# Attention iterations of a hybrid transformer layer: fillers placed by a written order in place of an even spread

**Profiler page.** How to read it: one execution, slowest core, us unless ns; L and a number is a source line. 1 busy time by engine, 2 the same in 40 slices (tenths; PEclk the granted TensorE clock), 3 DMA queues, 4 the chain that set the end, 5 groups by cost and what they waited for, 6 DMA issues and landing times.

```text
span 1783.0 us, 30584 instructions; the slowest of 8 cores (1777.8 to 1783.0 us)
## 1 busy us (share of the span) xinstructions
PE 1672.6 (94%) x12138; PEld 814.4 (46%) x12138; DVE 885.3 (50%) x1531; ACT 826.3 (46%) x1402; POOL 56.0 (3%) x70
## 2 busy tenths in 40 slices
PE   5897889999999999987999999999999999999999
PEld 2443444445544444444444444444444444444444
DVE  1377888988877777775332222232222222223222
ACT  2467888888888888876330411203212022130110
POOL 0210000000000000010100000000000000000000
PEclk9898999999999999998999999999999999999999
DMA  9964445443245222269752203122032220311101
GB/s 285 294 163 125 113 124 146 134 125 108 87 106 126 87 87 75 68 135 179 154 114 83 71 23 126 30 83 71 13 119 45 74 83 13 118 42 42 60 1 71
DMA packets 113534, 178.31 MB, mean 100 GB/s; under 512 B 58225, under 2 KB 75249, under 8 KB 113394
## 3 DMA queue, kind: packets, MB, share of 16 engines
q1 hardware_dynamic: 96562, 156.64, 28.4%
q0 software_dynamic: 16832, 19.73, 7.8%
HBM read 149.40 MB, written 33.55 MB: 103 GB/s over the span
## 4 chain that ended last, share of the span: by engine, by line
PE 61%; DVE 16%; ACT 10%; issue 8%; DMA 4%; DVEq 0%; ACTq 0%; SPq 0%
PE p_po L1021 17%; PE p_pss L999 17%; PE p_pss L993 17%; ACT t_P L1233 4%; DVE t_P L1342 3%; PE p_fb L831 2%; DMA t_stage<-w_mod 2%; PE p_fb L786 2%; PE p_pss L740 2%; DVE t_qk_bf L1310 2%; DVE t_xnT L1276 1%; PE p_po L938 1%; ACT t_sq L1084 1%; DVE t_T L1292 1%; DMA t_xres<-x 1%
## 5 line engine op out<-in xcount | busy, mean ns | idle before, releaser
L1246 ACT ACTIVATE t_sg<-p_pss 128x512 f32<-128x512 f32 x176 | 105.4, 599 | 695.9 <-PE p_pss L993 676.3
L1233 ACT ACTIVATE t_P<-p_pss 128x1024 bf16<-128x1024 f32 x378 | 376.6, 1017 | 79.9 <-PE p_pss L911 59.6
L1595 DVE TENSOR_TENSOR t_actT<-p_pss,t_sg 128x512 bf16<-128x512 f32 x176 | 121.7, 692 | 432.2 <-PE p_pss L999 371.3
L999 PE MATMUL p_pss<-t_xn2T,t_wu 128*128 128x512 bf16 x1408 | 332.6, 379 | 0.0
L993 PE MATMUL p_pss<-t_xn2T,t_wg 128*128 128x512 bf16 x1408 | 332.6, 379 | 0.0
L1021 PE MATMUL p_po<-t_wd,t_actT 128*128 128x512 bf16 x1408 | 305.2, 379 | 0.0
L786 PE MATMUL p_fb<-t_w_in_bf,t_xnT 128*128 128x512 bf16 (+1 forms) x1168 | 266.6, 362 | 8.0 <-DVE t_xnT L1276 6.4
L999 PEld LDWEIGHTS p_pss<-t_xn2T,t_wu 128*128 128x128 bf16 x1408 | 137.8, 98 | 166.1
L1021 PEld LDWEIGHTS p_po<-t_wd,t_actT 128*128 128x128 bf16 x1408 | 137.7, 98 | 166.2
L993 PEld LDWEIGHTS p_pss<-t_xn2T,t_wg 128*128 128x128 bf16 x1408 | 137.5, 98 | 165.0 <-issue 0.6
L1609 DVE TENSOR_TENSOR t_tmp<-p_po,t_g_bc 128x512 f32<-128x512 f32 x64 | 44.3, 692 | 219.0 <-PE p_po L1021 219.0
(11 more groups left out here) (160 smaller groups left out, 1415.5 us busy)
## 6 DMA issues: line engine op xcount, KB each, us to landing
t_stage<-w_mod SPq DMA_DIRECT2D x24, 1024.0 KB, 9.8
t_xt<-x SPq DMA_DIRECT2D x32, 512.0 KB, 4.9
t_xres<-x SPq DMA_DIRECT2D x32, 512.0 KB, 3.3
xs_scratch<-t_xres SPq DMA_DIRECT2D x32, 512.0 KB, 3.6
t_xin<-xs_scratch SPq DMA_DIRECT2D x32, 512.0 KB, 4.4
t_xrs<-xs_scratch SPq DMA_DIRECT2D x32, 512.0 KB, 3.3
out<-t_xrs SPq DMA_DIRECT2D x32, 512.0 KB, 2.6
t_wf<-w_in SPq DMA_DIRECT2D x8, 640.0 KB, 16.3
```

The lines of the kernel that those rows point to most:

```text
L999: mm = e.matmul(pu[J % 2], wu[g][:, k, jj * 128:(jj + 1) * 128], xn2T[blk % 2][:, k, :], start=(k == 0), stop=(k == 7))
L1233: act.on(e.activation(P[:, G % RP, :], pss[G % 2][:], AF.Exp), s_S, G + 1).then_inc(s_P, 1)
L1246: act.on(e.activation(sg[:], pg[J % 2], AF.Silu), s_pg, J + 1).then_inc(s_sg, 1)
L1595: dve.on(e.tensor_tensor(actT[:, j, :], pu[J % 2], sg[:], ALU.mult), s_pu, J + 1).then_inc(s_hid, 1)
```

**Timings so far.**

| quantity | value |
|---|---|
| time, median of 3 runs | 1789.47 us (1787.43 to 1896.37) |
| the profiled execution: its own time | 1784.59 us |
| its span on the slowest core, core 7 | 1783.0 us |
| spans of the 8 cores | 1777.8 to 1783.0 us |
| TensorE busy, its matmuls | 1672.6 us, 94% of the span |
| VectorE busy | 885.3 us, 50% |
| ScalarE busy | 826.3 us, 46% |
| PE matmul time of the FFN (lines 993, 999, 1021) | 332.6 + 332.6 + 305.2 us |
| chain that ended last | PE 61%, DVE 16%, ACT 10%, issue 8%, DMA 4% |

**Reference program.**

```python
h = modulate(rms_norm(x, norm1_g), sh1, sc1)          # latents; the context likewise
q_a, k_a, v_a, q_b, k_b, v_b = split(h @ w_in)        # 2304 columns
# group A: 8 query heads on 2 key heads, |i-j| <= 128, QK-norm, axial rotary, sink logit
# group B: 8 heads, 8 x 16 window on the 64-wide grid, QK-norm, learned relative bias
# latent queries of both also attend to all 256 context keys, in the same softmax
p = softmax(concat([s_local, s_ctx, sink]));  o = p_local @ v + p_ctx @ v_ctx
x = x + g1 * (concat([rms_norm(o_a), rms_norm(o_b)]) @ w_out)
h2 = modulate(rms_norm(x, norm2_g), sh2, sc2)
x = x + g2 * ((silu(h2 @ w_gate) * (h2 @ w_up)) @ w_down)   # hidden width 2816
```

**Change tried.**

`Pace`, the generators `between` and the table `VALUES` go. TensorE, ScalarE and VectorE get four written orders each: `fill` for iterations 0 to 5, `even` and `odd` for 6 to 33, `closing` for 34 to 37. The same operations are issued on the same tiles with the same buffers (6 of `P`, 2 of `pss`, 2 alternating PSUM banks for the rest); their places in the three streams differ, and so do the turns of the banks. A chunk and an output projection are called by halves (4 of 8 matmuls), and the square of a chunk on ScalarE is an operation of its own. The second half of `out_projection(m, 1)` and the values of the B tiles 1 to 4 move into the next iteration. `slot(n, kind, which)` gives the slot of that tile, or nothing where the tile does not exist.

```diff
-class Pace: ...
-def _value_steps(): ...
+def slot(n, kind, which):
+    return (SLOT[n, kind, which],) if (n, kind, which) in SLOT else ()
...
 # TensorE; S = scores, V = values; every S and V stands in "for G in slot(...)"
-                    for s in range(total):
-                        scores(G0[n] + s)
-                        for G in VALUES.get((n, s), ()):
-                            values(G)
-                        filler.step()
-                    filler.rest()
+            def even(it):
+                S(n, "A", "c0"); S(n, "A", "c1")
+                out_projection(m - 1, 1, 1)
+                chunk(x, 0, 0); chunk(x, 0, 1)
+                V(n - 1, "B", 1); S(n, "A", -1); S(n, "A", 0); V(n - 1, "B", 2)
+                chunk(x, 1, 0)
+                V(n - 1, "B", 3); V(n - 1, "B", 4)
+                chunk(x, 2, 0)
+                S(n, "A", 1); S(n, "B", "c0")
+                chunk(x, 2, 1)
+                V(n, "A", "c0"); query_transposes(x - 1)
+                S(n, "B", "c1"); V(n, "A", "c1")
+                chunk(x, 3, 0); V(n, "A", -1); chunk(x, 3, 1)
+                V(n, "A", 0); V(n, "A", 1); S(n, "B", 0); S(n, "B", 1)
+                merge_transposes(m)
+                chunk(x, 4, 0); chunk(x, 4, 1)
+                V(n, "B", "c0"); key_transposes(x - 1); V(n, "B", "c1")
+                S(n, "B", 2); S(n, "B", 3)
+                out_projection(m, 0, 0); V(n, "B", 0)
+                out_projection(m, 0, 1); out_projection(m, 1, 0)
+                S(n, "B", 4)
+            def odd(it): ...
+            def closing(it): ...
...
 # ScalarE
-                        act.on(e.activation(P[...], pss[...], AF.Exp), ...)
-                        fill.step()
+            def even(it):
+                exp A c0, A c1; x_square(x + 2); take_chunk(x, 0); exp A -1, A 0
+                take_chunk(x, 1); square_chunk(x, 0); square_chunk(x, 1); exp A 1
+                o_square_b(m); take_chunk(x, 2); roots1(...); exp B c0, B c1
+                take_chunk(x, 3); square_chunk(x, 2); exp B 0, B 1
+                take_chunk(x, 4); square_chunk(x, 3); o_square_a(n); exp B 2, B 3
+                roots2(it); exp B 4
...
 # VectorE
+            def even(it):
+                head_scale(x - 1); mask(n - 1, B 2); residual(m - 1, 1)
+                mask(n - 1, B 3), (n - 1, B 4); merge_half(n - 1, 0)
+                mask(n, A -1); divide_b(m); accumulate(it + 8)   # it < 20
+                rope(x); mask(n, A 1); merge_half(m, 1); take_queries(x - 1)
+                x_norm(x + 2); divide_a(n); take_mT(m); mask(n, B 0); rope_add(x)
+                take_keys(x - 1); head_sums(x); mask(n, B 1)
+                residual(m, 0); mask(n, B 2), (n, B 3)
```

The `+` lines above are the diff's calls, several to a line. In `odd` the values of B 2 to 4 of the tile before stand together behind the scores A 0, and VectorE also has `modulate_xnT`. In `closing` (TensorE):

```diff
+                S(n, "A", "c0"); out_projection(m - 1, 0, 0); V(n - 1, "B", 0)
+                out_projection(m - 1, 0, 1); out_projection(m - 1, 1, 0)
+                V(n - 1, "B", 1); S(n, "A", "c1"); S(n, "A", -1)
+                out_projection(m - 1, 1, 1)
+                S(n, "A", 0); V(n - 1, "B", 2); V(n - 1, "B", 3); S(n, "A", 1); V(n - 1, "B", 4)
+                xn2_transposes(x - NX)
+                S(n, "B", "c0"); S(n, "B", "c1"); V(n, "A", "c0"); V(n, "A", "c1"); S(n, "B", 0)
+                V(n, "A", -1); S(n, "B", 1); V(n, "A", 0); V(n, "A", 1)
+                V(n, "B", "c0"); V(n, "B", "c1"); S(n, "B", 2)
+                merge_transposes(m); S(n, "B", 3); S(n, "B", 4)
```

More of the change, by code:

```diff
@@ L75, in free @@
         return instruction if before is None else self.on(instruction, before[0], before[1])
[L78 to L92, removed]
 class Banks:
@@ new lines, in fill @@
+    def fill(x):
+        if x >= 2:
+            uses.append(("chunk", x, 0))
+        uses.append(("chunk", x, 1))
+        if x >= 2:
+            uses.append(("chunk", x, 2))
+        uses.append(("chunk", x, 3))
+        if x >= 3:
+            uses.append(("queries", x - 1))
+        if x >= 1:
+            uses.append(("keys", x - 1))
+        uses.append(("chunk", x, 4))
+        if x % 2:
+            uses.extend([("xnT", (x + 1) // 2, 0), ("xnT", (x + 1) // 2, 1)])
+    def even(it):
+        x, m, n = it, it - LAG - 1, it - LAG
+        uses.append(("chunk", x, 0))
+        uses.append(("chunk", x, 1))
+        uses.append(("chunk", x, 2))
+        uses.append(("queries", x - 1))
+        uses.append(("chunk", x, 3))
+        if it >= LAG + 2:
+            uses.append(("mT", m))
+        uses.append(("chunk", x, 4))
+        uses.append(("keys", x - 1))
+        if it >= LAG + 2:
+            uses.append(("out", m, 0))
+            uses.append(("out", m, 1))
@@ new lines, in odd, with closing @@
+    def odd(it):
+        x, m, n = it, it - LAG - 1, it - LAG
+        uses.append(("chunk", x, 0))
+        uses.append(("chunk", x, 1))
+        uses.append(("chunk", x, 2))
+        uses.append(("queries", x - 1))
+        uses.append(("chunk", x, 3))
+        uses.append(("mT", m))
+        uses.append(("chunk", x, 4))
+        uses.append(("keys", x - 1))
+        uses.append(("out", m, 0))
+        uses.append(("out", m, 1))
+    def closing(it):
+        x, m, n = it, it - LAG - 1, it - LAG
+        if it >= NX + 1:
+            uses.append(("out", m - 1, 0))
+            uses.append(("out", m - 1, 1))
+        uses.append(("xn2T", x - NX))
+        if it == NX:
+            uses.append(("queries", x - 1))
+            uses.append(("keys", x - 1))
+        uses.append(("mT", m))
+        if it == 37:
+            uses.append(("out", m, 0))
+            uses.append(("out", m, 1))
@@ L270, in _bank_turns @@
+    for it in range(LAST):
+        if it < LAG:
+            fill(it)
+            early = len(uses)
+        elif it >= NX:
+            closing(it)
+        elif it % 2:
+            odd(it)
+        else:
+            even(it)
     uses += [("mT", NT - 1), ("out", NT - 1, 0), ("out", NT - 1, 1)]
     uses += [("xn2T", t) for t in range(4, 8)]
-    early = uses.index(("chunk", LAG, 0))
     return {u: i % 6 if i < early else i % 2 for i, u in enumerate(uses)}
@@ L776, in xn_transposes, with chunk @@
                 tr.then_inc(s_T, 1)
-            def chunk(x, c):
+            def chunk(x, c, half):
                 width = 256 if c == 1 else 512
                 c0 = (1280, 0, 1792, 256, 768)[c]
[L781 to L784, removed]
+                bank, before = banks6[TURN["chunk", x, c]], None
+                if half == 0:
+                    bank, before = banks.take(("chunk", x, c), s_eC, c_count(x, c))
+                    pe.wait_ge(s_eT0, x // 2 + 1)
+                    pe.wait_ge(s_eT1, x // 2 + 1)
+                for k in range(8) if c == 1 else range(4 * half, 4 * half + 4):
                     pe.wait_ge((s_castq if c in (0, 2) else s_castk)[k], 1)
@@ L789, in chunk @@
                         pe.free(mm, before)
[L790 to L793, removed]
+                if c == 1 or half == 1:
+                    mm.then_inc(s_C, 1)
             def query_transposes(x):
@@ L846, in xn2_transposes @@
                 tr.then_inc(s_tr2, 1)
[L848 to L898, removed]
@@ new lines, in fill @@
+            def fill(x):
+                if x >= 2:
+                    chunk(x, 0, 0)
+                    chunk(x, 0, 1)
+                chunk(x, 1, 0)
+                if x >= 2:
+                    chunk(x, 2, 0)
+                    chunk(x, 2, 1)
+                chunk(x, 3, 0)
+                chunk(x, 3, 1)
+                if x >= 3:
+                    query_transposes(x - 1)
+                if x >= 1:
+                    key_transposes(x - 1)
+                chunk(x, 4, 0)
+                chunk(x, 4, 1)
+                if x % 2:
+                    xn_transposes((x + 1) // 2, 0)
+                    xn_transposes((x + 1) // 2, 1)
+                for q in {1: (8,), 2: (9,), 3: (10, 11)}.get(x, ()):
+                    pe.wait_ge(s_srep, 1)
+                    pe.wait_ge(s_row, 1)
+                    slab(q, pss[0], srep)
@@ L982, in pe_program @@
-            for s in range(3):
-                for G in VALUES.get((NT, s), ()):
-                    values(G)
+            def even(it):
+                x, m, n = it, it - LAG - 1, it - LAG
+                for G in slot(n, "A", "c0"):
+                    scores(G)
+                for G in slot(n, "A", "c1"):
+                    scores(G)
+                if it >= LAG + 2:
+                    out_projection(m - 1, 1, 1)
+                chunk(x, 0, 0)
+                chunk(x, 0, 1)
+                for G in slot(n - 1, "B", 1):
+                    values(G)
+                for G in slot(n, "A", -1):
+                    scores(G)
+                for G in slot(n, "A", 0):
+                    scores(G)
+                for G in slot(n - 1, "B", 2):
+                    values(G)
+                chunk(x, 1, 0)
+                for G in slot(n - 1, "B", 3):
+                    values(G)
+                for G in slot(n - 1, "B", 4):
+                    values(G)
```

(279 more changed lines are left out.)

474 lines of the change are left out of this document (250 added, 224 removed).

**Outcome.** Change in run time: -4.7%.

The changed kernel takes 1705.56 us (median of 4 runs) against 1790.24 us for the kernel before on the same chip: a ratio of 0.9527, 95% interval 0.9506 to 0.9549. The prediction was 1764.5 us with 1744 us as its lower end. The profiled execution has a span of 1704.5 us on its slowest core, core 0.

The account below looks back on a forecast made before the run. TensorE was taken to bound the attention part, and chains through VectorE the last four iterations. 1789.5 us less 18 us of idle time and 7 us in the last four iterations gave 1764.5 us, between 1744 and 1788 us.

Parts of the forecast that it names:

- No matmul is removed; the change can only win idle time before about 860 us.: TensorE idles some 45 us between 200 and 760 us; only idle time can be won, before about 860 us.
- Most of the 18.4 us for the bias multiplication, half of the 18.6 us for the divisions, 6 us given back: 18 us.: TensorE's waits in the attention part: 24 us won back, less 6 us as VectorE and ScalarE run fuller, 18 us.
- The values of the last B tiles go into the next iteration, behind two or three half chunks: At the iteration's end: later values for the last B tiles, aimed at the 18.4 us wait for the bias multiplication.
- The last four iterations, 7 us.: In the last four iterations, the output projection moved to the next iteration's start recovers about 6 us, clock perhaps 1 us.
- The slow side, a misplaced operation that costs in every iteration.: In 28 full iterations, a new TensorE wait of 1.6 us costs 45 us: 1816 us; slower by over 2%: 0.05.

**Why the prediction was wrong.**

The cause of the measured 84.7 us, in two parts. First and larger, the three written orders fit each other, so TensorE hardly waits any more in the 28 full iterations: its idle time there fell from 57.3 to 7.6 us. Second, TensorE's busy time there fell by 33.5 us for the same matmuls. Scores now stand in 194 runs of adjacent groups instead of 333, and each run costs 0.21 us of TensorE's time for the step from 128-row to 64-row matmuls and back, which the profile books as busy. With the neighbouring scores parted again into 331 runs, 22 to 27 us of busy time came back and the kernel took 15 us (by medians) to 23 us (by ratios) more; so the larger part of the gain stood without that saving.

**"No matmul is removed; the change can only win idle time before about 860 us."** This step failed in kind: it put the busy time at no change. With the same 12138 matmuls the busy time fell by 32.9 us. A comparison inside the trace of the kernel before would have shown it: four 512-column matmuls took 0.96 us ahead of a group of scores and 0.87 us ahead of anything else, 0.22 us each, and a lone group of scores of group A took 0.32 us although its two 512-column matmuls run side by side. With the neighbouring scores parted again, and ScalarE and VectorE left alone, the last seven full iterations took 144.9 us in place of 137.7, at no idle time and full clock in both, for 35 more runs: 0.21 us each. That kernel has as many runs as the kernel before and is still 11.6 us less busy in the full iterations (577.0 against 588.5 us); these are not explained by runs. Short waits that the profile books as busy are a likely cause, not shown.

**"Most of the 18.4 us for the bias multiplication, half of the 18.6 us for the divisions, 6 us given back: 18 us."** The idle part was sized at 18 us and measured 49.6 us; this is the largest error in the sum. The divisions did not keep half of their waits, both kinds fell to 1.2 us each between 200 and 720 us, and nothing was given back although VectorE was busy for 88% to 99% of the time. The reasoning looked at how full VectorE was, and what mattered was where in its stream it stood. Before, it waited 69.9 us at masks for their exponentials, in the case looked at with a division ready behind the mask, and 32.5 us for transposed queries, and at other times it came late to a bias multiplication behind a 1.88 us reduction. With VectorE alone set back to the even spread the kernel took 1740.7 us, 35 us (by ratios 43 us) more than with its written order, and TensorE's idle time in the full iterations was 41.3 us instead of 7.6. How much of the idle time each single move won was not measured.

**"The values of the last B tiles go into the next iteration, behind two or three half chunks", given as the reason for the gain.** By itself this explains little: with only these values one slot later in the kernel before, the wait for the multiplication fell from 21.2 to 1.8 us and the time by 0.4%, 7 us, because TensorE mostly waited for the next thing that VectorE brought late; its idle time in the full iterations fell from 57.3 to 47.5 us.

**The last four iterations, 7 us.** They took 80.6 us in place of 76.9, and some matmuls moved into them. The waits were not shortened, they only moved: that for the bias multiplication rose from 0.8 to 5.0 us, that for the divisions fell from 7.5 to 4.9 us. TensorE is busy for 60.7 and 61.9 us there, at a granted clock of 0.82 and 0.81, so no clock was won either.

**The slow side, a misplaced operation that costs in every iteration.** It did not come about, but it is real: with the even spread on ScalarE and VectorE against the new order of TensorE the kernel took 1900.2 us, with ScalarE's alone 1844.4 us, since ScalarE then stood for 95 us at chunks that TensorE did later, with exponentials behind. The written orders are a set; one of them without the others can be worse than none.

What bounds the full iterations now: TensorE, without a gap in the last seven. In iterations 13 to 19 VectorE is busy for 139.98 of 142.00 us as well, so there the next gain would have to come from both.

**What to carry to other kernels.**

When three engines work in lockstep through an iteration, look in each one's timeline for idle time ahead of an instruction with ready work behind it, and for a long instruction just ahead of one that another engine waits for; move these in all streams together, since moving the values alone mostly moved the wait. Do not take "busy" of TensorE as fixed by the number of matmuls: measure start to start what a group costs by its neighbour, and put groups of one row shape together as far as the engine that empties PSUM is ahead.

**What the runs showed of the hardware that was not expected.**

- A run of 64-row matmuls between 128-row ones costs 0.21 us, for one group as for two (entry 0.09, exit 0.11 us from start to start), and none of it appears as idle time.
- Switching between full-height matmuls of other tiles and shapes (512-column chunks, 65-column values) costs nothing measurable: two half chunks with values between them took 2 x 0.864 us, the whole chunk 1.727 us.
- The granted clock did not follow TensorE's share of idle time: with 167.7 us idle in 761.2 us (22%, ScalarE and VectorE spread) it was 0.96, with 16.2 us idle in 76.9 us (21%, the last four iterations before) it was 0.82.
